# Stores of the split left sides in the gate pass issued by ScalarE into a queue of their own

**Trace summary.** How to read it: one execution, slowest core, us unless ns; L and a number is a source line. 1 busy time by engine, 2 the same in 40 slices (tenths; PEclk the granted TensorE clock), 3 DMA queues, 4 the chain that set the end, 5 groups by cost and what they waited for, 6 DMA issues and landing times. The chain is left out here.

```text
span 1855.6 us, 24873 instructions
## 1 busy us (share of the span) xinstructions
PE 1828.2 (99%) x9342; PEld 1529.5 (82%) x9342; DVE 1286.8 (69%) x1639; ACT 749.9 (40%) x1285; POOL 152.9 (8%) x162
## 2 busy tenths in 40 slices
PE   9999899999999999999999999999999999999998
PEld 7788899978888888888888888888887888888887
DVE  8878877864458867676777967767677755554564
ACT  7776566753345332323225332232323222222342
POOL 1211222211000000000000000000000000000244
PEclk9999999999999999999999999999999999999999
DMA  6787645245576323332236422333234754544665
GB/s 230 286 289 277 236 185 200 92 159 196 202 279 243 130 85 107 124 104 89 86 115 234 140 93 85 114 118 107 85 107 156 277 218 159 185 139 178 240 205 191
DMA packets 134612, 312.88 MB, mean 169 GB/s; under 512 B 6416, under 2 KB 85264, under 8 KB 121104
## 3 DMA queue, kind: packets, MB, share of 16 engines
q1 hardware_dynamic: 134544, 311.99, 48.0%
HBM read 209.73 MB, written 102.24 MB: 168 GB/s over the span
## 5 line engine op out<-in xcount | busy, mean ns | idle before, releaser
L2002 PE MATMUL T<-tb_hi,sb_hi 128*128 128x512 f32 x616 | 239.9, 390 | 1.3 <-DVE sb_lo L1888 1.3
L2004 PE MATMUL T<-tb_hi,sb_lo 128*128 128x512 f32 x616 | 239.7, 389 | 0.0
L2003 PE MATMUL T<-tb_lo,sb_hi 128*128 128x512 f32 x616 | 239.6, 389 | 0.0
L1177 ACT ACTIVATE sb_hi<-sb_raw 128x1408 fp32r<-128x1408 f32 x56 | 77.4, 1382 | 291.0 <-PE T L2004 276.0
L1752 DVE TENSOR_TENSOR t_lo<-t_raw,t_hi 128x1536 fp32r<-128x1536 f32 x132 | 177.0, 1396 | 0.1
L2326 PE MATMUL T<-s_hi,t_hi 128*128 128x512 f32 x352 | 137.2, 390 | 0.5 <-DVE s_lo L1733 0.5
L2002 PEld LDWEIGHTS T<-tb_hi,sb_hi 128*128 128x128 f32 x616 | 115.6, 188 | 26.5 <-issue 1.9
L2326 PE MATMUL ZB<-s_hi,t_hi 128*128 128x512 f32 x352 | 137.1, 390 | 0.0
L2328 PE MATMUL ZB<-s_hi,t_lo 128*128 128x512 f32 x352 | 137.0, 389 | 0.0
L2328 PE MATMUL T<-s_hi,t_lo 128*128 128x512 f32 x352 | 137.0, 389 | 0.0
L2327 PE MATMUL ZB<-s_lo,t_hi 128*128 128x512 f32 x352 | 136.9, 389 | 0.0
(11 more groups left out here) (313 smaller groups left out, 4303.1 us busy)
## 6 DMA issues: line engine op xcount, KB each, us to landing
t_raw<-w_gu SPq DMA_DIRECT2D x44, 1024.0 KB, 4.8
act_d<-ac SPq DMA_DIRECT2D x22, 1792.0 KB, 8.0
sb_raw<-act_d SPq DMA_DIRECT2D x56, 704.0 KB, 4.2
h_d<-quarters SPq DMA_DIRECT2D x8, 1792.0 KB, 6.6
s_raw<-h_d SPq DMA_DIRECT2D x14, 1024.0 KB, 6.7
lb_hi<-hl_d SPq DMA_DIRECT2D x6, 1792.0 KB, 7.3
lb_lo<-hl_d SPq DMA_DIRECT2D x6, 1792.0 KB, 10.9
tb_raw<-w_dn SPq DMA_DIRECT2D x6, 1536.0 KB, 6.6
```

Source lines behind the costliest of these rows:

```text
L1177: e.activation(sb_hi[it % 2][:, :, :], sb_raw[it % 2][:, :, :], ACT.Copy).then_inc(sb_hi_done, 1)
L2002: e.matmul(out_ap, lhi, rhi, start=start, stop=False)
L2003: e.matmul(out_ap, lhi, rlo, start=False, stop=False)
L2004: return e.matmul(out_ap, llo, rhi, start=False, stop=stop)
```

**Old kernel.**

| what | value |
|---|---|
| time, median of 3 runs | 1857.35 us (1855.24 to 1857.4) |
| the profiled execution: its own time, its span | 1857.34 us, 1855.6 us |
| TensorE / VectorE / ScalarE busy, share of the span | 99% / 69% / 40% |
| gate pass 98 to 119 us of the span: TensorE / VectorE / ScalarE busy | 21.00 / 15.94 / 14.88 us of 21 |
| granted TensorE clock, 77 to 98 us, and in the stretches beside it | 0.92, 1.00 |
| SyncE's queue, 0 to 320 us: waits for landed stores of lb_lo before loads of quarters | 31.6 us, 3 times |

**Reference program.**

```python
h = rms_norm(x, norm_mix_pre[l])
z = h @ w_in[l]
...
g_in = jax.nn.gelu(z[..., o3:], approximate=False)
s_out = spatial_gating(g_in[..., :SGU_WIDTH], g_in[..., SGU_WIDTH:],
                       sgu_ln_g[l], sgu_ln_b[l], sgu_w[l], sgu_b[l])
```

**Modification.** ScalarE issues the stores of the split left sides, into its own queue, instead of SyncE. For pair 1 they stand around a weight split; for pairs 2 to 6 all four stand behind the second bank copy of the pair. The semaphore of the stores becomes one for each buffer.

```diff
@@ -204,7 +204,7 @@
-    hl_out, norm_step = sem("hl_out"), sem("norm_step")
+    hl_out, norm_step = pair("hl_out"), sem("norm_step")
...
@@ -283,7 +283,7 @@ (load_xq, SyncE)
                 if j >= 3:
-                    e.wait_ge(hl_out, 64 * (j - 2))
+                    e.wait_ge(hl_out[j % 2], 64 * ((j - 1) // 2))
...
@@ -291,14 +291,6 @@ (SyncE)
-            def store_hl(j, c):
-                first, end = ((1, 4), (4, 8))[c]
-                e.wait_ge(lsplit, 3 * j + (1, 3)[c])
-                e.dma_start(hl_d[NP - 1 - j, :, 0, first - 1:end - 1, :],
-                            lb_hi[j % 2][:, first - 1:end - 1, :].bitcast(F32)).then_inc(hl_out, 16)
-                e.dma_start(hl_d[NP - 1 - j, :, 1, first - 1:end - 1, :],
-                            lb_lo[j % 2][:, first:end, :].bitcast(F32)).then_inc(hl_out, 16)
...
@@ -321,27 +313,20 @@ (SyncE)
             load_xs(1)
             load_xs(2)
-            store_hl(1, 0)
-            store_hl(1, 1)
             load_xs(3)
             for j in range(2, NP - 1):
                 load_xq(j + 1)
-                if j == 2:
-                    store_hl(j, 0)
-                    store_hl(j, 1)
                 store_mixB(j - 2)
                 if j + 2 < NP:
                     load_xs(j + 2)
-                if j > 2:
-                    store_hl(j, 0)
-                    store_hl(j, 1)
...
-            e.wait_ge(hl_out, 64 * (NP - 2))
+            for b in range(2):
+                e.wait_ge(hl_out[b], 64 * (NP // 2 - 1))
             load_wq(B11)
...
@@ -730,11 +715,19 @@ (left_hi and after it, ScalarE)
                     if j >= 3:
-                        e.wait_ge(hl_out, 64 * (j - 2))
+                        e.wait_ge(hl_out[j % 2], 64 * ((j - 1) // 2))
...
+            def store_hl(j, c):
+                first, end = ((1, 4), (4, 8))[c]
+                e.wait_ge(lsplit, 3 * j + (1, 3)[c])
+                e.dma_start(hl_d[NP - 1 - j, :, 0, first - 1:end - 1, :],
+                            lb_hi[j % 2][:, first - 1:end - 1, :].bitcast(F32)).then_inc(hl_out[j % 2], 16)
+                e.dma_start(hl_d[NP - 1 - j, :, 1, first - 1:end - 1, :],
+                            lb_lo[j % 2][:, first:end, :].bitcast(F32)).then_inc(hl_out[j % 2], 16)
...
@@ -836,8 +829,10 @@ (ScalarE, pair 1)
             uv_copy(1, 0)
+            store_hl(1, 0)
             e.wait_ge(w_sum, 4)
             wu_hi_part(3, wu_raw[3])
+            store_hl(1, 1)
             stats_x(1)
...
@@ -868,6 +863,9 @@ (ScalarE, pairs 2 to 7)
                 uv_copy(j, 1)
+                if ahead:
+                    store_hl(j, 0)
+                    store_hl(j, 1)
                 if ahead:
                     if j > 2:
                         scale_xq(j + 1)
```

**Forecast.** TensorE nearly always busy, the ScalarE-VectorE loop almost as long. Issues 7.6 us less slack 1.3 gives 6.3; plus 0.9 start, less 1.2 store wait, some clock dip and about 1 overlap: about 5 us slower, 1862 us (1856 to 1868.5).

**After the run.** Run time went up by 0.53%.

The changed kernel takes 1866.11 us (median of 4 runs, 1865.66 to 1867.87) beside 1856.55 us for the kernel before (4 runs, 1855.24 to 1857.4): ratio 1.0053, 95% interval 1.004 to 1.0065.

A forecast was written before the change was run, and what follows sets the result against it.

The forecast's parts named there:

- the loop: Gate pass: from pair to pair, ScalarE and VectorE form a loop almost as long as TensorE's work, period 21.43 us.
- the issue: Ahead of the scalings for pairs 4 to 7: four store issues of 0.43 to 0.5 us each, 7.6 us in all.
- issues under running activations: On ScalarE: store issues that overlap with running activations would take off another 1 us or so.
- the slack: Gate pass: lb_lo is ready at 101.61 us, TensorE needs it at about 102.9 us; 1.3 us deducted.
- the start: Start of the gate pass: two issues precede a bank copy that TensorE already waits for, adding an estimated 0.9 us.
- the gain: First mixB store no longer queues behind pair 2's stores, which delayed a gate and TensorE: an estimated 1.2 us back.
- the freed queue: SyncE's freed queue ends waits on landed stores and the clock dip: 1854 us; faster by over 0.2% given 0.09.

**Why the prediction was right.**

The forecast named the cause and the sign: four issues ahead of the scaling, inside a loop of two engines. Its size was about half of what came: some 5 us slower, 1862 us, against 9.6 us. The measured 1866.11 us lies inside the range of 1856 to 1868.5 us, but the width of that range is what covered the terms judged wrongly below; to that extent it was luck.

**The main cause.** The kernel became slower because ScalarE's instruction stream stood still for the issue of four stores, just ahead of the scaling of the next quarters, in four pairs: 2.30, 2.77, 2.46 and 1.41 us, 8.94 us together. With the same stores behind the scaling the kernel took 1857.85 us instead of 1866.11 us, beside 1857.16 us for the kernel before; with small copies of 33 KB a pair at that place and all real stores left on SyncE it took 1864.09 us. The place of the issues is what costs, not the bytes nor the queue as such.

**Right: the loop.** The forecast said that ScalarE and VectorE form a loop from pair to pair that takes almost as long as TensorE's work, although TensorE is 99% busy and ScalarE 40%, and that an issue inside that loop lengthens it. The period of the scaling went from 21.43 to 24.32 us at the first two of the four. ScalarE's other waits in the pass (15.4, 13.5 and 5.0 us) did not shrink; by the order of the programs each of them waits for VectorE work that waits for ScalarE.

**Too small: the issue.** The forecast took 0.43 to 0.5 us for each of the four, 1.9 us a pair and 7.6 us in all. The first two of a pair took 0.33 to 0.46 us. The later two took 0.47 to 1.63 us; a pair's issues lasted 2.0 to 3.3 us, 11.1 us in the four pairs. The forecast took off about 1 us for issues under running activations; the bank copy handed out ahead of them hid about 0.55 us a pair, 2.2 us in all, which leaves the 8.9 us. SyncE's own issues of the same stores had already shown 1.59 us for the last one, and the forecast quoted it without using it. With small copies the gap was 1.22 us in three pairs of four; at that price four pairs would lose 4.9 us, so, as an estimate, about 4 us of the 8.9 us come from later issues that took longer. What lengthens them is open.

**Wrong: the slack.** The forecast deducted 1.3 us that TensorE had in hand before it needed the next residue (lb_lo). TensorE first waited elsewhere, for a bank sum that stands behind the sums of the new quarters in VectorE's program (2.54 us). And no slack came off the sum: the next pass begins when VectorE's last gate is done (TensorE waits 0.65 us for it before the change and 0.68 us after), so the loop's whole delay of 7.7 us arrives there.

**Wrong, with little weight: the start.** The forecast gave 0.9 us for the issues of pair 1. The bank copy that TensorE waits for there came 0.4 us later (47.04 and 47.42 us), 0.1 us of which was already there before the first issue; the wait grew from 1.14 to 1.42 us, and by the next pair the kernel was 0.1 us late. The issues went out while ScalarE was busy with a weight split.

**Not shown: the gain.** The forecast put 1.2 us back for a store of the gated output that no longer queues behind the stores of pair 2. In the profile VectorE's wait of 1.39 us for it is indeed gone and the kernel is 1.37 us ahead by 88 us. But the wait was gone as well in the run with small copies, where the stores of pair 2 stayed on SyncE, and with only pairs 1 and 2 moved the time was that of the kernel before (ratio 1.0000). So that wait can be absent with those stores left where they were, and it can't be booked for the change.

**Not borne out: the freed queue.** The strongest argument for a faster kernel was that SyncE, freed of the stores, would no longer wait for landed ones and that a fall of the granted clock would go. SyncE's waits for landed stores of lb_lo, ahead of its loads of quarters, grew instead, from 31.6 us in three to 41.6 us in four. They held nobody: ScalarE waited 0.2 us for a load of quarters before and not at all after. The clock of 0.92 in 77 to 98 us did go (1.00 after), but 0.92 came in 98 to 119 and in 140 to 161 us.

**Not foreseen: the clock in a later stage.** TensorE waits 2.37 us at the first groups of the feed-forward layer, before and after. Behind that wait the changed kernel ran eight matmuls at the lower clock and lost 1.6 us; the profile of the kernel before did not. Gaps 8.9 us, less 1.4 us from the wait that was absent, less 0.4 us in the output projection, plus 1.6 us there, gives the 8.7 us between the two profiles. The forecast of about 5 us was too small by the issue's size, by the slack, and by a gain that no run shows.

**What to carry to other kernels.**

A DMA issue is work for the engine that issues it: price a burst by the issues of the same transfers in the trace, with their longest (on SyncE one such burst of four ran from 92.86 to 96.38 us), and find what stands right behind it in that engine's program. Here eight scalings already handed out covered 3.3 us of issuing at no cost in time; the same issues ahead of work that others wait for cost all that the work still running did not cover, with ScalarE only 40% busy on average. The 34 us of ScalarE's waits inside its loop with VectorE took up nothing, so idle time in such a loop should not be counted as slack.

**What the runs showed of the hardware that was not expected.**

- Moving the stores to ScalarE's queue did not make them land sooner by much: the median from issue to landing of the 1024 KB stores is 10.8 and 12.5 us from SyncE and 10.5 and 12.1 us from ScalarE. The page "DMA: Bandwidth & Descriptors" of the Trainium skill (section Issuing engines are not separate DMA queues) says that DMAs started by several engines run on the same 16 DMA engines, and that spreading them saves only the time to start them. These landings fit that.
- An issue can begin before work that stands ahead of it in the same engine's program: in pair 2 the first of the four issues began 4.5 us before the bank copy ahead of them (67.46 and 71.96 us), and all four were over before it.
- After one and the same wait of TensorE the granted clock fell in some executions and not in others. The wait of 2.37 us ends at 604.53 us before and at 611.78 us after. This is the window of 600 to 630 us before, and then after (us, busy time and count of TensorE, weight loads, VectorE, ScalarE and GpSimd, granted clock, DMA share, GB/s):

```profile
600.00:630.00 30.00, 27.64 (x127) 22.71 (x126) 28.01 (x39) 11.40 (x16) 0.00 (x0) 1.00 0.35 132
```

```profile
600.00:630.00 30.00, 27.64 (x120) 22.58 (x119) 27.33 (x33) 13.73 (x17) 0.00 (x0) 0.94 0.46 187
```

After the change eight matmuls behind the wait follow each other every 0.43 us in place of 0.227 us, which is the lower of the two levels, 1.2 GHz. The run with small copies and the run with only pairs 1 and 2 stored by ScalarE had it too (0.94 over the same 30 us, each losing 1.5 us there); the kernel before and the run with the issues behind the scaling had not (1.00). Over the whole execution the mean granted clock of the kernel before was 0.999 in 8 of 20 runs, 0.998 in 11 and 0.997 in one, which fits falls that come and go with one and the same kernel. Whether the change has a part in the fall here is not settled. In the gate pass the clock also fell after two of TensorE's new waits, of 2.54 and 2.71 us (0.92 in 98 to 119 and in 140 to 161 us), but there the time is the loop's, and the sum of the gaps leaves nothing over for it.
